# Four-layer decoder trunk on eight cores: five waits changed, and layer B's projections turned round

### What does this kernel compute?

```python
def short_conv_mixer(x, buf, w_in, conv_w, w_out):
    h, b_gate, c_gate, z = jnp.split(x @ w_in, 4, axis=-1)
    conv, new_buf = causal_dwconv(c_gate * h, buf, conv_w)
    return (jax.nn.silu(z) * b_gate * conv) @ w_out, new_buf

# rglru_mixer
    u, z = jnp.split(x @ w_in, 2, axis=-1)
    uc = causal_dwconv(u, buf, conv_w) + conv_b
    r, i = sigmoid(uc @ w_a + b_a), sigmoid(uc @ w_x + b_x)      # per block
    a = exp(log_a);  b = jnp.sqrt(-jnp.expm1(2.0 * log_a)) * (i * uc)
    h = scan(h = a * h + b);   y = (silu(z) * h) @ w_out

# nsa_mixer
    proj = x @ w_in                        # queries, 6 key/value groups, gates, z
    kv_c = einsum(blocks, w_cmp)           # cached and new pages, compressed by 32
    o = gated sum of compressed, selected and window attention
    return (o * silu(z)) @ w_out
```

### What does the change do?

1. **Layer A's threads.** `C8` has three buffers in place of two, and PE and ACT run one unit further behind (5 and 6 empty steps).
2. **`b_proj`.** The keys, values and gates loop comes first, then `Q_UNITS`, query tile 1 in front for all eight slices. Weights are laid out in that order. The twelve `KA`/`KCA` table DMAs are issued straight after the first weight loads; the tables, memsets and slopes of `b_attn` (`pool_at_early`), the mask and the first two `QA` loads (`sp_at_early`) move into `b_proj`.
3. **`b_attn` to `b_sample`.** PE marks its end without waiting, does two z units, and waits then. The loads of `b_z0` and `b_z1` are issued at the start of `b_attn`.
4. **`b_sample`.** z/2 goes through Tanh in place of Silu, and DVE makes the product in two operations. Four z units, three steps, and then two steps per z unit.
5. **Layer C.** The Exp of the round before comes after each u eviction (`act_c_u`), the clip moves from DVE (`dve_c_min`) to POOL, and the scans run two units ahead of `dve_c_iu`.

```diff
     layer_a(0, "a0")
     wb = inp["b_w_in"][0]
+    add("b_kvR1", _wtile(wb, np.arange(1024, 1536)))
+    add("b_kvR2", _wtile(wb, np.concatenate([np.arange(1536, 1840), -np.ones(512 - 304, np.int64)])))
     for m in range(2):
         add(f"b_q{m}", _wtile(wb, np.arange(m * 512, m * 512 + 512)))
-    add("b_kvR1", _wtile(wb, np.arange(1024, 1536)))
...
+def act_c_u(K, u, m, tt, t):
...
+    for nb in range(C_NB + 1):
+        for i in range(10):
+            if nb < C_NB:
+                act_c_u(K, *c_units(nb)[i], t)
+            if nb > 0:
+                u, m, tt = c_units(nb - 1)[i]
+                n = TT[tt][1]
+                act.wait_ge("c_r", u)
+                act.op.activation(out=t["aa"][u % 10][:, 0:n], in_=t["aa"][u % 10][:, 0:n], func=AF.Exp, scale=t["ch"][:, m:m + 1], bias=t["ch"][:, m:m + 1]).then_inc(*act.mark("c_a", u))
         if nb > 0:
             act_c_roots(K, nb - 1, t)
...
-            if nb > 0:
-                u, m, tt = c_units(nb - 1)[i]
-                dve_c_min(K, u, tt, t)
-        for i in range(10):
-            if nb > 0:
+        for i in range(10 + 2):
+            if nb > 0 and i < 10:
                 u, m, tt = c_units(nb - 1)[i]
                 dve_c_scan(K, u, m, tt, t)
-            if nb < C_NB:
-                u, m, tt = c_units(nb)[i]
+            if nb < C_NB and i >= 2:
+                u, m, tt = c_units(nb)[i - 2]
                 dve_c_iu(K, u, tt, t)
...
+                pool.wait_ge("c_a2", u)
+                pool.op.tensor_scalar(out=t["rt"][u % 10][:, 0:n], in0=t["rt"][u % 10][:, 0:n], scalar1=1.0, scalar2=None, op0=ALU.min).then_inc(*pool.mark("c_min", u))
...
+Q_UNITS = [(c, tt) for tts in ((1,), (0, 2, 3, 4)) for m in range(2) for tt in tts for c in range(4 * m, 4 * m + 4)]
...
     pool = K.pool
-    for m in range(2):
-        pool_weights(K, f"b_q{m}")
+    pool_weights(K, "b_kvR1")
...
-    pool_weights(K, "b_kvR1", 2)
...
+    pool_weights(K, "b_q1", 1)
+    pool_at_early(K, early)
...
     sp.op.dma_start(out=K.d_gts[:, :], in_=b["GTh"][:, 0:T]).then_inc(*K.mark("bgts", 0, 16))
+    sp_at_early(K, early)
...
-    for i in range(3):
+    for i in (2, 0, 1):
         pool.op.memset(t["QA"][i][:, :, :], 0.0).then_inc(*pool.mark("qz", i))
...
+def pool_attn(K, t):
+    pool = K.pool
+    pool_weights(K, "b_z0", 2)
...
+    sp.wait_ge("bq", (7, 1))
     for k in range(2):
-        load(k)
+        sp_at_load(K, t, k)
...
-    return dict(c, C8=[sb(f"cC{i}", [128, 2048], F32, es) for i in range(2)], WT=sb("cWT", [128, 2048], F32, es), PR=[sb(f"cPR{i}", [128, 8, 256], BF16, es) for i in range(2)],
+    return dict(c, C8=[sb(f"cC{i}", [128, 2048], F32, es) for i in range(3)], WT=sb("cWT", [128, 2048], F32, es), PR=[sb(f"cPR{i}", [128, 8, 256], BF16, es) for i in range(2)],
...
     SW = c["SW"]
-    for _ in range(4):
+    for _ in range(5):
         yield
...
+def z_steps(i):
+
+    if i < 4 or i > 32:
+        return 0
+    return 3 if i == 4 else 1000 if i == 32 else 2
...
+    pe.wait_ge("at_ev", UNITS[-1]["bri"])
+    for i, (m, tt) in enumerate(Z_ALL):
+        if i == 2:
+            stage_wait(pe, "pe", "b_attn")
+        pump(thread, z_steps(i))
...
-        act.op.activation(out=tmp[i % 3][:, 0:n], in_=K.psum(("bz", m, tt))[:, 0:n], func=AF.Silu).then_inc(*K.act.mark("b_sz", (m, tt)))
...
+        act.op.activation(out=tmp[i % 3][:, 0:n], in_=K.psum(("bz", m, tt))[:, 0:n], func=AF.Tanh, scale=0.5).then_inc(*act.mark("b_t", i))
...
+        dve.op.scalar_tensor_tensor(out=x, in0=x, scalar=1.0, in1=K.psum(("bz", m, tt))[:, 0:n], op0=ALU.add, op1=ALU.mult).then_inc(*dve.mark("b_s", i))
+        dve.wait_ge("b_s", i)
+        dve.op.scalar_tensor_tensor(out=gsl, in0=x, scalar=0.5, in1=gsl, op0=ALU.mult, op1=ALU.mult).then_inc(*dve.mark("b_gz", i))
```

More of the change, by code:

```diff
@@ L291, in stage_end @@
             E.wait_ge("end_" + other, stage)
+def stage_end(K, E, me, stage):
+    stage_mark(K, E, me, stage)
+    stage_wait(E, me, stage)
 def setup(K):
@@ L1061, in pe_b_proj @@
     K.wdone[K.widx["b_kvR2"]] = ("br2_mm", 16)
+    for c, tt in Q_UNITS:
+        w = pe_weights(K, f"b_q{c // 4}")
+        t0, n = TTB[tt]
+        ps = K.b4.take(("bq", c, tt), ("bq", (c, tt)))
+        for k in range(8):
+            ins = pe.op.matmul(ps[:, 0:n], lhsT=w[:, k, (c % 4) * 128:(c % 4) * 128 + 128], rhs=K.XH[:, k, t0:t0 + n], start=(k == 0), stop=(k == 7))
+        ins.then_inc(*pe.mark("bq_mm", (c, tt)))
+        K.wdone[K.widx[f"b_q{c // 4}"]] = ("bq_mm", (c, tt))
 def act_b_proj(K, b, t):
     act = K.act
-    for c in range(8):
-        for tt in range(5):
-            t0, n = TTB[tt]
-            act.wait_ge("bq_mm", (c, tt))
-            act.op.activation(out=K.G[:, c, t0:t0 + n], in_=K.psum(("bq", c, tt))[:, 0:n], func=AF.Identity, scale=0.125).then_inc(*act.mark("bq", (c, tt)))
     for s in range(17 + 2):
@@ L1433, in pool_attn @@
         if it["br"] == 0 and it["pair"] in SLOT_LOADS:
-            slopes(SLOT_LOADS[it["pair"]])
+            pool_at_slopes(K, t, SLOT_LOADS[it["pair"]])
         pool.wait_ge(f"gr{u % 4}", u)
@@ L1460, in sp_attn @@
     sp.wait_ge("nm0")
[L1462 to L1474 removed]
+    sp.wait_ge("bq", (7, 1))
     for k in range(2):
[L1477 removed]
+        sp_at_load(K, t, k)
+def sp_attn(K, t):
+    sp = K.sp
     done = 0
@@ L1571, in act_comp @@
     act = K.act
-    for _ in range(5):
+    for _ in range(6):
         yield
@@ L2041, in layer_B @@
             sp_attn(K, t)
-            stage_ends(K, "b_attn")
+            for E, me in K.streams():
+                stage_mark(K, E, me, "b_attn")
+                if me != "pe":
+                    stage_wait(E, me, "b_attn")
         es_p.close()
```

193 lines of the change are left out of this document (85 added, 108 removed).

### What does the profiler show before the change?

How to read it: one execution, slowest core, us unless ns; L and a number is a source line. 1 busy time by engine, 2 the same in 40 slices (tenths; PEclk the granted TensorE clock), 3 DMA queues, 4 the chain that set the end, 5 groups by cost and what they waited for, 6 DMA issues and landing times.

```text
span 2448.4 us, 35774 instructions; the slowest of 8 cores (2426.5 to 2448.4 us)
## 1 busy us (share of the span) xinstructions
PE 1875.9 (77%) x11769; PEld 884.0 (36%) x11769; DVE 1388.7 (57%) x1952; ACT 1106.0 (45%) x1611; POOL 861.4 (35%) x841
## 2 busy tenths in 40 slices
PE   3577676898958888988999969758764536799995
PEld 1333333443533333323333335524322213355542
DVE  1344444481217997677654533347667777555567
ACT  0111111154326666666688749326654543522222
POOL 1000000083233355555443344347233245600028
PEclk9787878898979999999999979778877768899998
DMA  9443333266341120020100087576200005621126
GB/s 165 123 120 104 103 103 103 51 202 135 84 84 19 31 52 24 26 51 20 34 16 18 10 126 116 96 186 199 58 18 18 1 0 146 193 61 35 35 68 202
DMA packets 71605, 198.30 MB, mean 81 GB/s; under 512 B 12377, under 2 KB 38055, under 8 KB 62137
## 3 DMA queue, kind: packets, MB, share of 16 engines
...
## 4 chain that ended last, share of the span: by engine, by line
PE 47%; DVE 23%; issue 9%; DMA 7%; ACT 6%; POOL 6%; POOLq 1%; DVEq 1%; SPq 0%; ACTq 0%; PEld 0%; PEldq 0%
PE ps L529 16%; PE ps L1309 7%; PE ps L1291 6%; DVE s_at_d L1404 4%; PE ps L365 4%; DVE s_c_uc L817 3%; DVE s_cPR L1544 3%; PE ps L1019 2%; POOL s_ln_R L454 2%; DVE s_a_c L603 2%; DMA s_ring<-wt 2%; ACT s_PT L1340 2%; PE ps L1974 2%; POOL s_ln_rs L448 2%; DMA s_XH<-xT 1%
## 5 line engine op out<-in xcount | busy, mean ns | idle before, releaser
L1340 ACT ACTIVATE s_PT<-ps 128x1024 bf16<-128x1024 f32 (+4 forms) x576 | 464.3, 826 | 183.1 <-PE ps L1293 89.4
L529 PE MATMUL ps<-s_XH,s_ring 128*128 128x416 bf16 (+1 forms) x2560 | 507.8, 365 | 46.5 <-DMA s_XH<-xT 40.6
L529 PEld LDWEIGHTS ps<-s_XH,s_ring 128*128 128x128 bf16 x2560 | 268.0, 105 | 275.7 <-issue 108.5
L365 PE MATMUL ps<-s_ring,s_G 128*128 128x512 bf16 (+1 forms) x1088 | 255.1, 392 | 86.9 <-POOL s_G L945 47.7
L1404 DVE RECIPROCAL s_at_d<-s_at_d 128x512 f32<-128x512 f32 x96 | 320.9, 3343 | 0.0
L1291 PE MATMUL ps<-s_QA,s_KA 128*128 128x512 bf16 (+3 forms) x1088 | 301.8, 342 | 23.0 <-ACT s_PT L1340 21.8
L544 ACT ACTIVATE s_a_h<-ps 128x416 f32<-128x416 f32 (+1 forms) x80 | 41.1, 514 | 475.0 <-PE ps L529 475.0
L584 DVE TENSOR_TENSOR s_a_ext<-ps,s_a_h 128x416 f32<-128x416 f32 (+1 forms) x80 | 46.7, 583 | 293.0 <-ACT s_a_h L544 293.0
L1309 PE MATMUL ps<-s_PT,s_ones 128*64 128x512 bf16 (+4 forms) x1152 | 205.6, 342 | 0.0
L1437 POOL TENSOR_TENSOR s_at_o<-s_at_o,s_GR 128x512 f32<-128x512 f32 x96 | 111.0, 1156 | 225.1 <-DVE s_at_o L1402 202.8
L1401 DVE TENSOR_SCALAR s_at_d<-ps 128x512 f32<-128x512 f32 x96 | 63.5, 661 | 214.3 <-PE ps L1309 200.0
...
## 6 DMA issues: line engine op xcount, KB each, us to landing
...
```

What stands on the lines that cost most here:

```text
L365: ins = pe.op.matmul(ps[0:n, :], lhsT=K.G[:, k, t0:t0 + n], rhs=w[:, k, :], start=(k == 0), stop=(k == 7))
L529: ins = pe.op.matmul(ps[:, 0:n], lhsT=w[:, k, q * 128:(q + 1) * 128], rhs=K.XH[:, k, t0:t0 + n], start=(k == 0), stop=(k == 7))
L1340: act.op.activation(out=t["PT"][it["k"] % 3][0:nk, :, lo:hi], in_=S[0:nk, :, lo:hi], func=AF.Exp).then_inc(*act.mark("at_p", n))
```

### How fast was the old version?

| | |
|---|---|
| time, 3 runs | median 2448.43 us (2446.14 to 2455.68) |
| profiled execution | 2449.85 us; slowest core (core 4) spans 2448.4 us |
| other cores | 2426.5 to 2445.4 us |
| busy on core 4 | PE 1875.9, DVE 1388.7, ACT 1106.0, POOL 861.4 us |
| granted TensorE clock, mean | 0.883 of full speed on core 4 |

### What happened to the run time?

New time over old: 0.9036, so faster.

The changed kernel takes 2213.33 us (median; 2211.2 to 2215.38), before it 2447.85 us (2446.14 to 2455.68). The ratio of the runs is 0.9036, 95% interval 0.9014 to 0.9059: faster by 9.6%, 234.5 us. The forecast was 2198, range 2165 to 2245. The profiled execution of after takes 2215.22 us; its slowest core is core 2, span 2213.5. In some executions of the experiments single cores took about 294 us for layer A's first stretch, at a lower clock, in place of 269; where a total holds such a core, stage lengths on a core without it decide.

What follows compares the result with a forecast made beforehand. No engine bounds the whole; TensorE is busy 1875.9 of 2448.4 us and mostly waits otherwise, while DVE's chain with ACT counts in layer C. -174 - 10 - 32 - 36 = -252 against 2449.85 gives 2198, range 2165 to 2245.

Steps and rivals of the forecast that it cites:

- Layer A: Layer A's first projections: TensorE's idle time before 32 compression steps goes, clock rises to 0.99, end at 305.4; -174 us.
- rival (a): Layer A: the clock stays at 0.81, the stretch ends at 370, -113 and not -174, time 2259; chance 0.12.
- `b_proj`: Layer B's projections to first attention matmul: setup hides under the queries, against a later start on `kvR2`; -10 us.
- rival (c): Layer B's projections: `kvR2` lands after 34 us, not 17.0; this part becomes +7, time 2215; chance 0.08.
- A second term: Start of attention: no half clock for seven microseconds after a rest of 26 us; -3.4 us.
- Sample stage: Attention's end through sample stage: early z units and Tanh for Silu, end at 1560 against 1592.2; -32 us, range -20 to -40.
- DVE's second operation per z unit: Sample stage: the added operation of about 0.7 us hides, as DVE is busy for 61.65 of 161.9.
- The sum of TensorE's work: Sample stage: from 1414, 30 z units at 1.75 and some 50 steps at 1.98 us end at 1555 to 1567.
- The Tanh step: Sample stage: Tanh and Exp share a table set, so ScalarE's 66 us of table loads go, only partly TensorE's wait.
- rival (d): Sample stage: Tanh and Exp displace each other, up to 26 pairs of loads stay, the gain goes, 2230; chance 0.04.
- Layer C: Layer C: shorter round ends, phase 2 and phase 1 units, less waits for roots; -36 us, range -20 to -45.
- Rival (b): Layer C: the clip on POOL stops DVE for its whole length, -36 becomes -18, time 2216; chance 0.13.

### Why was the prediction right, and where its steps missed?

**Layer A** held: 10.5 us of waits where I had none, clock 0.97 (I used the 0.99 of the last layer), end at 303.2 for 305.4. That the delay does it was shown by undoing it; rival (a), a clock that stays at 0.81 with TensorE's 287 busy us, did not come. Busy time fell to 252.2 with the clock. The rival read a mean as a level: the 0.81 before was a change between 1.00 and 0.50, and the halves went with the idle times. A clock that does stand at 0.81 exists, in single cores of four experiments, and costs 25 us and not 61 (last section). That none of the changed kernel's four executions had such a core (mean clocks 0.914 to 0.927) is luck.

**`b_proj`**: the interval to the first attention matmul shrank by 1.4 and not by 10 on core 2, and by 12.4 on core 4, the core of the rows before (246.2, 233.8). The term that spreads them is `kvR2`: I took 17.0 us from the earlier trace rows; it took 20.0 on core 2, where TensorE stood 23.88 us, and 10.7 on core 4. Neither is the 34 of rival (c); with the load alone in the queues it takes 10 on core 2. The slow group of cores sets the program's time. A second term did not come: -3.4 for an attention that no longer starts at half clock. Before, the clock stood at 0.50 from the first attention matmul on (first row, core 4); after, it fell right behind it (second row):

```profile
728.60:737.00 8.40, 6.79 (x19) 1.34 (x20) 1.82 (x3) 5.10 (x5) 0.38 (x1) 0.50 0.97 108
```

```profile
548.00:560.00 12.00, 10.10 (x35) 2.22 (x36) 4.55 (x3) 7.30 (x7) 2.90 (x3) 0.57 0.96 188
```

Attention takes 671.8 to 678.6 us over the eight cores, 673.3 to 679.1 before. No run undoes the new order of layer B's projections, so what this part is worth as a whole rests on these intervals.

**Sample stage** is where a step failed: "DVE's second operation per z unit (about 0.7 us) hides: DVE is busy for 61.65 of 161.9". DVE's share of busy time was the wrong number to read. What counted was what stands behind the z operations in DVE's queue, the key copy, and for whom: TensorE. The copy waits for Tanh and for both operations, and the second took 1.2 us on average and up to 2.57, not 0.7, beside GpSimd's copy. Before the change one z unit lay between two steps and covered such a delay; two steps per z unit took this cover away, which I did not price: with one step per z unit and both operations kept the waits fall from 20.0 to 3.8 us. The sum of TensorE's work also began at 1414 with z units and steps at once, when the first step could come only with the tables, 18 us after attention, as before. The Tanh step itself was right, and rival (d) did not come: ScalarE loads no table in the stage, where it loaded 51 before (26 ahead of Silus, 25 ahead of Exps), and undoing the step costs 23 to 36 us more. That gain was given back by a new wait and a clock that fell behind it. With the z operations moved the interval from the end of attention to the output projection takes 174.2 us, 30.0 less than before where I had -32: the sum was right for a schedule that the change did not have. What the four early z units give was not tested apart.

**Layer C** gave 57 and not 36. Phase 2's unit (2.9 forecast, 2.95 measured) and round ends (1.4 and 0.85) were right; phase 1's was 3.21 where I had 3.44; and the 8 us that I charged for scans that wait for a root at a round's start did not come. The last round did pay: 8.3 us of idle time for a root, 4 us net, where I had 2. Rival (b) did not come: GpSimd's clip was 1.39, not 0.54, yet a unit of phase 1 became shorter. GpSimd now has 0.58 + 1.11 + 1.39 = 3.08 us per unit of 3.21 and rests for 0.16 of it: it is a bound beside DVE already at a clip of 1.39, not from 2.0 on as I said. So the clip's move gives 10 us in phase 1, takes 4 back in the last round, and is worth 6. Undone one by one, Exps, scan lead and clip give 20, 24 and 6 of the 57.
The Trainium skill ("SBUF — State Buffer", section "Who interferes with whom") lets a DVE operation with two SBUF inputs and a reading GpSimd exclude one another whole. In the sample stage the trace agrees (2.20 and 1.97 for 0.69 beside a copy of 1.04, ending 0.56 after it). In layer C it does not in full: three taps, 2.17 us when GpSimd rests, and GpSimd's three operations of 3.08, at their shortest 0.52 + 0.87 + 1.25 = 2.64, fit into 3.21.
